# Three blocks instead of two in the chunk-by-chunk start of a stage, and a PSUM bank for the fourth

### Which function is being tuned?

```python
x = x + rms_norm_2(stick_breaking_mixer(rms_norm_2(x, g[0]), w_qkv, w_out), g[1])
y = memory_cross_attention(rms_norm_2(x, g[2]), mem_n, w_q, w_kv, w_o)
x = x + rms_norm_2(y, g[3])
y = swiglu_ffn(rms_norm_2(x, g[4]), w_gate_up, w_down)
x = x + rms_norm_2(y, g[5])

def memory_cross_attention(h, mem_n, w_q, w_kv, w_o):
    q = (h @ w_q).reshape(B, S, 4, 256)
    ...
    s = einsum('bthd,bmhd->bhtm', q, k) * 256 ** -0.5      # per head of 256 features
    p = softmax(s)
    ...
def swiglu_ffn(h, w_gate_up, w_down):
    gate, up = split(h @ w_gate_up, 2)
    return (silu(gate) * up) @ w_down
```

### Which lines change?

At both boundaries the wave takes three blocks instead of two. Block 3 of xq1 gets bank 4 and block 3 of gu1 bank 6, each with a wait for the last reader of that bank. The low part of block xq1 2 is now made in the middle of the norm before the wave, after the add into X of chunk 0. The place of the scores of head 0 in TensorE's stream stays as it is.

```diff
-         ("xkv1", 8): 3, ("xkv1", 9): 4, ("xkv1", 14): 3, ("xkv1", 15): 4}
+         ("xkv1", 8): 3, ("xkv1", 9): 4, ("xkv1", 14): 3, ("xkv1", 15): 4,
+         ("xq1", 3): 4, ("gu1", 3): 6}
...
-                    ("xkv1", 14): [zd[7, 0]], ("xkv1", 15): [zd[7, 1]]}[name, m]
+                    ("xkv1", 14): [zd[7, 0]], ("xkv1", 15): [zd[7, 1]],
+                    ("xq1", 3): [eva[AT["xkv1", 0, 15]]], ("gu1", 3): [al["xa1", 3]]}[name, m]
...
@@ pe_wave
-            ids = [q.block(WAVE[post], 0, m) for m in range(2)]
+            ids = [q.block(WAVE[post], 0, m) for m in range(3)]
...
@@ dve_post_norm
                 if m:
                     add(m - 1)
+                if post == "sbo" and m == 1:
+                    dve_split(q, AT["xq1", 0, 0])
             add(7)
...
@@ pe_cross
             for m in range(8):
-                if l == 0 or m > 1:
+                if l == 0 or m > 2:
                     pe_block(q, f"xq{l}", 0, m, T2, xs)
...
                 for h, k in xa_cores(m):
                     pe_xa_core(q, l, h, k)
...
@@ pe_ffn_rows
-                        if x:
+                        if 2 * x + e > 2:
                             pe_block(q, "gu1", 0, 2 * x + e, T2, xs)
...
                     q.wait_ge(*xex[1, 3, 1])
+                    q.wait_ge(*evd[AT["gu1", 0, 3]])
```

### Where does the old version spend its time?

One profiled execution on the slowest core, in us unless ns is written; L12 is line 12 of the kernel. 1 busy time (PEld: TensorE's weight loads), 2 busy tenths in 40 slices (PEclk: granted clock), 3 DMA queues, 4 the chain that ended last, 5 costly groups with the idle time before them and its releaser, 6 DMA issues.

```text
span 1653.2 us, 31661 instructions
## 1 busy us (share of the span) xinstructions
PE 1617.5 (98%) x12726; PEld 1555.9 (94%) x12726; DVE 1147.4 (69%) x1927; ACT 956.3 (58%) x1743; POOL 329.0 (20%) x306
## 2 busy tenths in 40 slices
PE   8999999999998999999999999999999999999998
PEld 7999989999997899999999999999999998989997
DVE  7999977555577865556776756766688867576555
ACT  7787865644456665544756545544466765454444
POOL 0001012244442222346311202000251111100000
PEclk9999999999999999999999999999999999999999
DMA  5443434555532356566545535556564444445553
GB/s 196 147 127 117 128 125 143 179 176 170 183 106 82 91 171 195 181 186 186 164 128 173 172 102 177 170 177 181 174 195 154 140 136 145 127 145 178 189 187 119
DMA packets 74593, 257.32 MB, mean 156 GB/s; under 512 B 8272, under 2 KB 11728, under 8 KB 74320
## 3 DMA queue, kind: packets, MB, share of 16 engines
q1 hardware_dynamic: 74448, 255.31, 49.4%
HBM read 254.23 MB, written 1.05 MB: 154 GB/s over the span
## 4 chain that ended last, share of the span: by engine, by line
PE 83%; DVE 9%; ACT 3%; issue 3%; POOL 2%; DMA 0%; DVEq 0%; SPq 0%; POOLq 0%; ACTq 0%
PE pb L154 81%; DVE WL L173 2%; DVE TMP L185 2%; PE pb L157 1%; DVE SCR L185 1%; POOL X L173 1%; DVE SCR L173 1%; POOL SQ L173 1%; ACT SCR L163 1%; ACT WH L163 1%; ACT SCR L164 0%; DVE HNL L185 0%; ACT ASH L163 0%; ACT Rbuf L163 0%; DVE MX L194 0%
## 5 line engine op out<-in xcount | busy, mean ns | idle before, releaser
L173 DVE TENSOR_TENSOR WL<-RAW,WH 128x1024 fp32r<-128x1024 f32 (+4 forms) x504 | 599.7, 1195 | 16.5 <-ACT WH L163 16.2
L163 ACT ACTIVATE WH<-RAW 128x1024 fp32r<-128x1024 f32 (+4 forms) x504 | 504.9, 1004 | 137.8 <-PE pb L154 137.8
L154 PE MATMUL pb<-HNH,WH 128*128 128x256 f32 (+1 forms) x1992 | 575.3, 289 | 2.4 <-issue 1.1
L154 PE MATMUL pb<-HNH,WL 128*128 128x256 f32 (+1 forms) x1992 | 564.9, 284 | 0.0
L154 PE MATMUL pb<-HNL,WH 128*128 128x256 f32 (+1 forms) x1992 | 564.7, 283 | 0.0
L154 PE MATMUL pb<-ASH,WH 128*128 128x256 f32 (+2 forms) x1384 | 399.4, 289 | 4.5 <-DVE WL L173 3.9
L154 PE MATMUL pb<-ASH,WL 128*128 128x256 f32 (+2 forms) x1384 | 394.3, 285 | 0.0
L154 PE MATMUL pb<-ASL,WH 128*128 128x256 f32 (+2 forms) x1384 | 393.7, 284 | 0.0
L154 PEld LDWEIGHTS pb<-HNH,WH 128*128 128x128 f32 x1992 | 375.8, 189 | 9.5 <-issue 4.3
L154 PEld LDWEIGHTS pb<-HNL,WH 128*128 128x128 f32 x1992 | 374.8, 188 | 2.3
L154 PEld LDWEIGHTS pb<-HNH,WL 128*128 128x128 f32 x1992 | 376.2, 189 | 0.0
(11 more groups left out here) (176 smaller groups left out, 1916.9 us busy)
## 6 DMA issues: line engine op xcount, KB each, us to landing
RAW<-in_w_gu SPq DMA_DIRECT2D x88, 512.0 KB, 4.1
RAW<-in_w_up SPq DMA_DIRECT2D x64, 512.0 KB, 3.7
RAW<-in_w_down SPq DMA_DIRECT2D x64, 512.0 KB, 3.5
RAW<-in_w_ssd SPq DMA_DIRECT2D x48, 512.0 KB, 3.5
RAW<-in_w_xkv SPq DMA_DIRECT2D x32, 512.0 KB, 4.1
RAW<-in_w_mlin SPq DMA_DIRECT2D x24, 512.0 KB, 4.1
RAW<-in_w_sbqkv SPq DMA_DIRECT2D x24, 512.0 KB, 3.5
RAW<-in_w_fd SPq DMA_DIRECT2D x22, 512.0 KB, 3.5
```

Of the source, the lines that this page charges most:

```text
L154: return self.eng.matmul(o, l, r, start=start, stop=stop, skip_group_check=skip) if self.eng else Nothing()
L163: return self.eng.activation(o, i, f, bias=bias, scale=scale)
L173: return self.eng.tensor_tensor(o, a, b, op) if self.eng else Nothing()
```

### What were the times without the change?

| what | value |
|---|---|
| time, median of 3 (range) | 1654.75 us (1654.55 to 1655.0) |
| profiled execution, time and span | 1655.02 us, span 1653.2 us |
| PE busy | 1617.5 us (98%) |
| DVE, ACT busy | 1147.4 us (69%), 956.3 us (58%) |
| granted TensorE clock | 0.997 of full speed |
| chain that ended last | PE 83%, DVE 9%, ACT 3%, issue 3% |
| one low part of a block's weights on DVE (L173, WL<-RAW,WH) | mean 1195 ns |
| one block of 24 matmuls on PE in this stretch | 1389.47 to 1392.31 us |
| PE after the second wave: first matmul of block gu1 4 | 1469.94 us |
| PE idle before the first chunk of the two waves | 0.99 us and 0.70 us |

### Faster or slower?

About level: a run takes 0.30% more time than it did.

| | before | after |
|---|---|---|
| median of 9 runs each, us | 1655.07 | 1660.48 |
| lowest to highest, us | 1654.55 to 1655.68 | 1658.16 to 1662.2 |
| profiled execution, time and span, us | 1655.02, 1653.2 | 1658.90, 1657.1 |
| PE busy, us | 1617.5 | 1618.2 |

The ratio is 1.0030, with a 95% interval of 1.0021 to 1.0038: slower, by 0.3%. The nine runs after fall in two groups. Four lie at 1658.16 to 1658.9 us with a mean granted clock of 0.997, five at 1660.48 to 1662.2 us with one of 0.995 or 0.996. The profiled execution belongs to the first group, so its trace shows the waits that the change makes and not what the second group adds.

A forecast was written before the change was run, and what follows sets the result against it. The prediction took TensorE (98% busy) to bound the kernel: 1654.75 us plus 2.9 lost at the first boundary and 0.5 at the second gave 1658.15 us. Predicted 1658.1 us, range 1656.3 to 1660.2.

The forecast's parts named there:

- Little to take in the waves: Both waves: a third block's matmuls fill nearly all TensorE idle time between chunks, about 0.7 us in the first, perhaps 1.5 us in both.
- The split ahead of chunk 0: First boundary: the moved split (1.2 us) delays TensorE's first chunk about 1.1 us; last sum of squares at about 1391.5.
- The lost cover: First boundary: without block 2 covering the chain to 1/rms, TensorE idles about 2.3 us; scores near 1395.2, 2.9 us lost.
- The second boundary: Second wave: gu1 4 waits for the bank of gu1 1, its successor some 0.3 us for weights; 0.5 us lost.
- A granted clock that falls after the longer idle: TensorE's clock after the longer idle: a fall would cost more instead; no size or chance given.

### Why was the prediction right in its sum and short of the median?

**The main cause.** TensorE's instructions are taken in their order, and the attention scores of head 0 need two blocks of the query projection that can leave PSUM only when 1/rms is there. Before, the third block (block 2) stood ahead of the scores and covered that wait. The change pulls it forward into the wave, the stretch in which TensorE follows VectorE chunk by chunk, and to have its weights ready puts a weight split into VectorE's path ahead of these chunks. So TensorE stands idle for 2.05 us ahead of the wave (0.99 us before) and for 2.12 us ahead of the scores (nothing before). These two waits are nearly the whole loss in the executions with a mean clock of 0.997: those of the changed kernel took 1658.16 to 1658.9 us, about 3.5 us more than before. In five of nine its granted clock was lower, and they took 1660.48 us and more; these set the median of 1660.48.

**Little to take in the waves: right.** The forecast was about 1.5 us of idle time that the third block could fill in the two waves, 0.7 us of it between the sums of squares of the first. About 1.2 us was filled: 0.5 in the first wave, where a chunk now takes 1.52 us with 1.49 of work, and 0.6 in the second.

**The split ahead of chunk 0: right, somewhat more than said.** Forecast: 1.1 us more wait and the last sum of squares at 1391.5; it came at 1391.62, and the low part of chunk 0 was 1.39 us later. The split took 1.75 us there instead of the 1.2 counted, and the operation behind it 0.47 instead of 0.95. With the split alone added to the kernel before, the time rose by 1.25 us.

**The lost cover: right.** Forecast: about 2.3 us idle ahead of the scores and the scores near 1395.2. Measured: 2.12 us and 1395.40, that is 2.91 us lost at this boundary (0.18 us of the shift was there before it) against 2.9 forecast. With three blocks at the first boundary and the split cut to 8 of 1024 columns (a kernel that leaves out the rest of that low part), the idle stretch stayed at 2.12 us and the time was 1.74 us over before.

**The second boundary: right.** Forecast 0.5 us; the change made there alone gave 0.53 us, though that run's interval includes no change. Its trace has new waits of 0.45 us for a bank and 0.28 us for weights behind the wave, and with the idle time filled in the wave the blocks behind come 0.59 us later.

**The sum and the term that it left out.** The parts measured alone, 1.25 + 1.74 + 0.53, make 3.5 us, against 3.4 forecast. On the 1655.07 us of the kernel before this is 1658.6 us, which is where the executions with a mean clock of 0.997 lie. What the sum has no term for is the clock. A granted clock that falls after the longer idle was named as something that "would cost more instead", without a price or a chance, while the median carries it: 1660.48 less about 1658.5 is 2 us. So the change cost 5.4 us and not 3.4. The median also lies 0.3 us above the top of the stated range (1660.2); the kernel before ran 0.3 us slower beside it (1655.07) than in the three runs that the forecast starts from (1654.75), and with that the median is at the very top of the range. That the range was wide enough to hold the cost of the clock was not worked out, and is luck.

One execution shows a fall of the clock directly. In the kernel with the first boundary alone the clock went from 1.00 to 0.50 behind the 2.05 us idle stretch, matmuls came 0.21 us apart instead of 0.12, and two chunks of the wave took 4.66 us instead of 3.26: 1.4 us. And when both idle stretches of the changed kernel were filled with matmuls of constants, as long as the real waits let them, all ten runs lay at 1658.28 to 1659.5 us: the upper group was gone. The kernel before has four idle stretches of 0.5 to 1.0 us at these boundaries and no such group. An estimate from these numbers: 3.4 us at half the clock take 0.001 off the mean of an execution of 1657 us. The two slower runs at a mean of 0.996 would then have one fall more than those at 0.997, and the three at 0.995 (1661.52 to 1662.2 us, 3.0 to 3.7 us over 1658.5) two, which fits about twice 1.4 us. The fit is loose elsewhere: the runs of the kernel before at 0.996 were not slower than the others, and the two at 0.995 with the split alone only by 1.3 and 1.7 us.

Such falls are not peculiar to this place. Busy time by stretch as in the experiments (PE busy and matmuls, PEld, DVE, ACT, POOL, granted clock, DMA share, GB/s), kernel before and then after:

```profile
528.00:529.00 1.00, 1.00 (x10) 0.97 (x10) 0.97 (x2) 0.33 (x1) 0.89 (x1) 1.00 0.00 0
```

```profile
527.00:528.00 1.00, 1.00 (x5) 0.82 (x4) 0.97 (x2) 0.72 (x2) 1.00 (x2) 0.53 0.30 109
528.00:529.00 1.00, 1.00 (x6) 1.00 (x6) 0.93 (x4) 0.00 (x0) 0.28 (x1) 0.50 0.00 0
```

In the changed kernel's trace the clock falls here, where the longest wait of TensorE in the 5 us before was 0.65 us; in the kernel before it stays up with the same waits. The kernel before in its turn has a granted clock of 0.50 from 226 to 228 us, behind a wait of 2.48 us at 224.04. So a mean clock alone doesn't say where a run lost it, and an idle stretch of 2 us is not needed for a fall. That the upper group comes from the first boundary rests on three things: with that boundary changed alone six of seven runs were below 0.997 and with the second alone none of ten, with its stretches filled the group was gone, and one trace shows the fall there.

The Trainium skill, page "TensorE: Matmul & The Clock Gate", section "What's actually happening", says that the array's clock is gated by how busy TensorE has been recently, with two states, half rate and full rate, and that the monitor runs freely, not in step with the kernel. The trace with the fall in the wave agrees with the two levels: 0.50 and 1.00, that is 1.2 and 2.4 GHz, with 0.85 and 0.95 only in stretches of 1 us that have a change in them. A free-running monitor would also explain why the same instructions with the same waits fell in either group from one run to the next; no run here shows that directly.

**What stays open.** No trace caught a fall of the clock behind the second stretch, ahead of the scores. With the split cut short, when the stretch ahead of the wave was back at 0.99 us, three of ten runs still were about 1.9 us slower at a lower mean clock, so the second stretch can perhaps do it too. But with the split alone, and no stretch above 1.01 us, two of ten were 1.3 and 1.7 us slower than the median of the other eight as well, and none of these runs has a trace. Nor was it tried to fill one stretch alone.

### What carries over to other kernels?

Work that stands behind a latency chain may be what hides it: before pulling a block forward into an idle place, look at which wait it covers where it is, and what else in the same in-order stream waits for that chain. Here about 1.2 us of idle time was filled and nearly 4 us made (1.06 us more ahead of the wave, 2.12 ahead of the scores, 0.46 and 0.28 behind the second wave). On TensorE, count an idle stretch twice: once for its length, and once for the half-rate clock that may follow it in some executions, which one profile need not show; the list of all runs with their clocks does. Here four matmuls of constants in each of the two waits kept the clock in all ten runs (mean 0.996 or more, none above 1659.5 us) and cost nothing.

### What did the runs show of the hardware?

- Behind an idle stretch of 2.05 us the granted clock fell to half in one execution (0.50 for about 3.4 us, at a cost of 1.4 us), and did not in another with the same stretch (1.00 throughout the wave, in the profiled execution of the changed kernel). The latter fell at 527 us, behind waits of 0.65 and 0.33 us, where the kernel before kept 1.00.
- The split took 1.75 us beside an add of GpSimd, and 1.22 us elsewhere. Cut to 8 columns it still took 0.69 us at the same place. VectorE and GpSimd in the kernel with the short split:

```profile
1377.95 0.84 POOL L174 TENSOR_TENSOR X<-X,SCR 128x256 f32<-128x256 f32 x1 [7.72 <-DVE SCR L186]
```

```profile
1378.13 0.69 DVE L174 TENSOR_TENSOR WL<-RAW,WH 128x8 fp32r<-128x8 f32 x1
```

The add ends at 1378.79, the small split at 1378.82: it seems to have stood behind the add. The Trainium skill, page "SBUF — State Buffer", section "SBUF: two separate sides", says that a VectorE instruction with two SBUF inputs and a GpSimd instruction that reads SBUF exclude each other for a whole instruction. The traces agree, as far as the rough times of GpSimd can show it: in the kernel before, the operation at this place (0.95 us instead of 0.47) paid this, and the split put there pays it in its stead, about 0.5 us either way (0.95 against 0.47 us, 1.75 against 1.22).
